# Weight transfers of the first block: single tiles, v weights in four pieces, mixing matrix behind them

## The edit

Tiles 4 to 11 are transferred one by one. The v weights go in four transfers of two k slices each, with a name each, and `Wt` is transferred behind them; its triangular masking on GpSimd is issued in the third group rather than the second. In the first block the v matmuls run by pairs of k slices across the four banks, each pair waiting for its own transfer; the other blocks keep their order. Bytes, matmuls and their results are the same.

```diff
@@ V_group
-        bks = []
-        for q, (ti, _) in enumerate(grp):
-            bk = nbank()
-            bks.append(bk)
-
-            def fn(pe, bk=bk, ti=ti):
-                for k in range(8):
+        bks = [nbank() for _ in grp]
+
+        def vmm(bk, ti, k0, k1):
+            def fn(pe):
+                for k in range(k0, k1):
                     ii = pe.matmul(bk.t[0:P, :], lhsT=hT[B.h][:, k, ti * 128:ti * 128 + P], rhs=wv_bf[:, k, :],
                                    start=(k == 0), stop=(k == 7))
                 return ii
-            op("pe", fn, r=["wv"] + [("hTk", B.h, k) for k in range(8)], w=[bk.res])
+            op("pe", fn, r=[("wv", k // 2) for k in range(k0, k1, 2)] + [("hTk", B.h, k) for k in range(k0, k1)],
+               w=[bk.res])
+        if B.i == 0:
+            for k in range(0, 8, 2):
+                for bk, (ti, _) in zip(bks, grp):
+                    vmm(bk, ti, k, k + 2)
+        for q, (ti, _) in enumerate(grp):
+            bk = bks[q]
+            if B.i > 0:
+                vmm(bk, ti, 0, 8)
             s6i = nxt("st6", 4)
             s6 = st6[s6i]
             op("dve", lambda e, bk=bk, s6=s6: e.bn_stats(out=s6[0:P, :], in_=bk.t[0:P, :]),
@@ transfers ahead of the adaLN matmuls
     for i in range(0, 4):
         win_dma(i)
-    for i in range(4, 8, 2):
-        win_dma(i, 2)
-    load("pool", Wt[:].rearrange("p h t -> p (h t)"), wsT[:, :], "Wt")
-    for i in range(8, 12, 2):
-        win_dma(i, 2)
+    for i in range(4, 12):
+        win_dma(i)
@@ transfers behind them
-    load("pool", wv_bf[:].rearrange("p k c -> p (k c)"), wv_l[:, :], "wv")
+    for q in range(4):
+        load("pool", wv_bf[:, 2 * q:2 * q + 2, :].rearrange("p k c -> p (k c)"), wv_l[:, 1024 * q:1024 * q + 1024],
+             ("wv", q))
+    load("pool", Wt[:].rearrange("p h t -> p (h t)"), wsT[:, :], "Wt")
     prep_load(B1, 0, buf=4, q="pool")
@@ main loop
-            if b == 0 and j == 1:
+            if b == 0 and j == 2:
                 wt_ops()
```

## The computation

```python
def mixer_layer(x, c, conv_buf, w_ada, b_ada, g_norm, w_in, conv_w, g_v, b_v, w_s, b_s, w_out):
    # x: (B, T, D); c: (B, D); conv_buf: (B, CONV_K-1, CONV_CH)
    mod = jax.nn.silu(c) @ w_ada + b_ada                               # (B, 3D)
    shift, scale, gate = jnp.split(mod[:, None, :], 3, axis=-1)
    h = rms_norm(x, g_norm) * (1 + scale) + shift
    p = h @ w_in                                                       # (B, T, 3584)
    h_a, b_a, c_a, z_a, u_b, v_b, z_b = jnp.split(p, splits, axis=-1)  # 512 each
    # group A: short gated convolution (causal depthwise width-3)
    s = c_a * h_a
    ...
    y_a = b_a * conv * jax.nn.silu(z_a)
    # group B: chunked spatial-gating MLP
    v_n = layer_norm(v_b, g_v, b_v)
    y_b = u_b * chunk_spatial_mix(v_n, w_s, b_s) * jax.nn.silu(z_b)    # tril(W_s) per head, chunks of 128
    y = jnp.concatenate([y_a, y_b], axis=-1) @ w_out
    return x + gate * y, new_buf, v_n
```

## The kernel as it stood

| | us |
|---|---|
| time, median of 3 runs (lowest to highest) | 359.27 (358.94 to 360.8) |
| the profiled execution's own time | 360.02 |
| span of its slowest core (all cores) | 358.5 (354.5 to 358.5) |
| TensorE matmuls busy | 295.0 (82% of the span) |
| VectorE / ScalarE / GpSimd busy | 188.6 / 123.3 / 106.0 |
| chain that ended last: TensorE / DMA / VectorE | 58% / 15% / 9% |
| of it the transfer of `wv_bf` | 13% |

### Its profile

One profiled execution on the slowest core, in us unless ns is written; L12 is line 12 of the kernel. 1 busy time (PEld: TensorE's weight loads), 2 busy tenths in 40 slices (PEclk: granted clock), 3 DMA queues, 4 the chain that ended last, 5 costly groups with the idle time before them and its releaser, 6 DMA issues.

```text
span 358.5 us, 5587 instructions; the slowest of 8 cores (354.5 to 358.5 us)
## 1 busy us (share of the span) xinstructions
PE 295.0 (82%) x1792; PEld 152.0 (42%) x1792; DVE 188.6 (53%) x346; ACT 123.3 (34%) x215; POOL 106.0 (30%) x150
## 2 busy tenths in 40 slices
PE   0322498696999999599999999998999999979840
PEld 0212243242444444244445544444655557756410
DVE  0321133345465453735778755666774566847682
ACT  2511122208452224512354634344615234141120
POOL 5370652111331721221225425113321212212310
PEclk9999999989899999899999999999999999999995
DMA  6999999999999911057015343201261102860222
GB/s 147 203 170 169 167 168 179 219 212 186 167 181 162 193 52 60 30 133 250 2 59 176 96 141 129 71 0 66 112 184 53 31 0 93 231 178 0 80 99 117
DMA packets 13564, 44.50 MB, mean 124 GB/s; under 512 B 1760, under 2 KB 2144, under 8 KB 12384
## 3 DMA queue, kind: packets, MB, share of 16 engines
q0 software_dynamic: 6176, 21.24, 33.2%
q1 hardware_dynamic: 7360, 22.91, 20.4%
HBM read 51.02 MB, written 8.85 MB: 167 GB/s over the span
## 4 chain that ended last, share of the span: by engine, by line
PE 58%; DMA 15%; DVE 9%; issue 6%; ACT 6%; POOL 4%; DVEq 0%; POOLq 0%; ACTq 0%
PE pb L466 33%; DMA wv_bf<-wv_l 13%; PE pb L660 11%; PE pb L563 9%; DMA xa<-x_p 2%; PE pb L392 2%; ACT junk L367 2%; DVE ob L679 2%; POOL win_bf L343 1%; PE pb L713 1%; PE pb L612 1%; DVE ob L676 1%; DVE ob L701 1%; DVE ob L677 1%; ACT hT L408 1%
## 5 line engine op out<-in xcount | busy, mean ns | idle before, releaser
L466 PE MATMUL pb<-hT,win_bf 128*128 128x512 bf16 (+3 forms) x960 | 181.0, 347 | 4.2 <-ACT vn_bf L581 1.7
L466 PEld LDWEIGHTS pb<-hT,win_bf 128*128 128x128 bf16 x960 | 93.7, 99 | 84.8 <-issue 11.1
L660 PE MATMUL pb<-wout_bf,yT 128*128 128x512 bf16 (+1 forms) x272 | 61.5, 379 | 1.0 <-POOL yT L632 1.0
L681 ACT ACTIVATE junk<-ob 128x1024 bf16<-128x1024 f32 (+1 forms) x17 | 18.0, 1056 | 80.1 <-DVE ob L679 60.9
L632 POOL TENSOR_TENSOR yT<-tmp,tmp 128x512 bf16<-128x512 f32 (+3 forms) x20 | 23.4, 1170 | 65.0 <-DVE tmp L622 48.2
L526 POOL TENSOR_TENSOR yT<-tmp,tmp 128x512 bf16<-128x512 f32 (+3 forms) x20 | 22.4, 1119 | 60.5 <-DVE tmp L521 43.3
L660 PEld LDWEIGHTS pb<-wout_bf,yT 128*128 128x128 bf16 (+1 forms) x272 | 25.6, 98 | 30.5 <-issue 1.4
L507 DVE SCALAR_TENSOR_TENSOR tmp<-spad,pv,tmp 128x512 f32<-128x512 f32 (+2 forms) x40 | 26.7, 668 | 21.0 <-ACT tmp L500 13.1
L563 PE MATMUL pb<-wv_bf,hT 128*128 128x512 bf16 (+1 forms) x136 | 32.0, 394 | 2.9 <-DMA wv_bf<-wv_l 2.9
L392 PE MATMUL pb<-ident,xn 128*128 128x128 bf16 (+1 forms) x136 | 11.8, 238 | 24.7 <-DVE xn L378 16.9
L603 DVE TENSOR_TENSOR tmp<-pb,tmp 128x512 f32<-128x512 f32 (+3 forms) x20 | 11.9, 596 | 33.5 <-ACT tmp L602 33.3
(11 more groups left out here) (77 smaller groups left out, 231.7 us busy)
## 6 DMA issues: line engine op xcount, KB each, us to landing
y_p<-ob SPq DMA_DIRECT2D x16, 512.0 KB, 2.7
xc<-x_p SPq DMA_DIRECT2D x14, 512.0 KB, 7.2
wada<-wada_l POOLq DMA_DIRECT2D x6, 1024.0 KB, 30.5
xa<-x_p POOLq DMA_DIRECT2D x10, 512.0 KB, 35.4
win_bf<-win_l POOLq DMA_DIRECT2D x10, 512.0 KB, 40.2
xa<-x_p SPq DMA_DIRECT2D x8, 512.0 KB, 5.8
wout_bf<-wout_l POOLq DMA_DIRECT2D x2, 1024.0 KB, 60.6
win_bf<-win_l POOLq DMA_DIRECT2D x4, 256.0 KB, 25.5
```

Of the source, the lines that this page charges most:

```text
L466: ii = pe.matmul(bk.t[:, 0:B.N], lhsT=win_bf[:, m, k, :], rhs=hT[B.h][:, k, 0:B.N], start=(k == 0), stop=(k == 7))
L660: ii = pe.matmul(bk.t[R, :], lhsT=yT[B.y][:, k, ti * 128:ti * 128 + P], rhs=wout_bf[:, n, k, :], start=(k == 0), stop=(k == 7))
L681: op("act", lambda e: e.activation(out=junk[R, :], in_=o[R, :], func=AF.Square, accum_out=st[R, 0:1]), r=[ores], w=[sres, "junk"])
```

## Forecast, written ahead of the run

It took the kernel around the change to be bound by its weight stream, not the TensorE. v ending 6.2 us earlier, less 1.9 us for late statistics, left 4.3; 359.3 - 4.3 gave 355.0 us, range 352.8 to 357.6.

## Measured

Faster: a run takes 1.2% less time than it did.

| | before | after |
|---|---|---|
| time, median (lowest to highest) | 359.28 (358.94 to 360.8) | 355.38 (354.88 to 355.58) |
| ratio after to before | | 0.9881, 95% interval 0.9851 to 0.9911 |
| span of the slowest core (all cores), profiled execution | 358.5 (354.5 to 358.5) | 353.7 (350.4 to 353.7) |
| TensorE matmuls busy | 295.0 | 293.3 |

The prediction was 355.0 us, range 352.8 to 357.6.

A forecast was written before the change was run, and what follows sets the result against it.

The forecast's parts named there:

- The stall goes: In the first block TensorE's 2.89 us wait for the v weights goes; v ends near 71.9, 6.2 us earlier.
- v at full pace: The first block's 32 v matmuls, without the stall, take 6.9 us instead of 8.75.
- The new wait in front of the fourth group: In the first block TensorE waits some 3 us for tiles 12 and 13, landing at 75.6, perhaps with slow clock after.
- The late statistics: Behind the first block's v, the statistics chain starts 3.0 rather than 1.1 us after the last matmul, costing 1.9 us.
- should pass through: The remaining 4.3 us passes through ScalarE's queue, which released the TensorE at 89.60; nothing later waits for the stream.

## Looking back

### Why the prediction was right, and where its sum was lucky

**The main cause.** Some three quarters of the 3.9 us (359.28 to 355.38, ratio 0.9881) come of running the first block's v by k slices, each waiting for its own quarter of the weights. With the slices alone, the tiles still in pairs and the mixing matrix still ahead, the kernel took 356.0 us beside 358.8 for the kernel before (ratio 0.9909, interval 0.9877 to 0.9940). With every transfer as in the change but v in the old tile order it took 358.4 (0.9976, interval 0.9950 to 1.0002). What the other transfers add to the slices is not told from nothing. The v pieces landed by 66.7 us, and v started at 63.9: the first matmuls don't need the last piece. The Trainium skill ("DMA: Bandwidth & Descriptors", section "Why a DMA increments its semaphore by 16 and not by 1") says that only the full count tells that a transfer's data have landed and that a value below it does not tell which bytes have. So one transfer means one wait for the whole, and a separate transfer for each slice is what lets work start early. No run here waits for less than a full count; what the traces show is that four transfers are not enough by themselves: with each tile needing all four, the slowest core waited 2.4 us for the last of them.

**The stall goes.** The prediction let the third group end at 65.0 and v at 71.9. They ended at 63.9 and 70.9 on the slowest core. Right, and 1 us better, since the first 64 matmuls of the block also took less (15.1 against 16.1 us).

**v at full pace.** It expected no slow clock without the stall. Right: v took 7.0 us on all eight cores; before, it took 8.6 to 8.7 on four of them, behind waits of 2.2 to 2.9 us, and 7.0 on the others, three of them behind waits of 1.7 to 2.2.

**The new wait in front of the fourth group (weight tiles 12 to 15).** It expected tiles 12 and 13 at 75.6 and a wait of some 3 us, perhaps with a slow clock behind it, and took nothing off for it. They landed at 74.9, and the waits were 1.9 to 4.0 us. On five of eight cores nothing was the right price. There, as on every core of the kernel before, the second transposes of the group, where ScalarE's queue released the TensorE, started 8.5 us behind the first v eviction. On the other three, which had the longest waits (3.6 to 4.0 us) and a slow burst behind them, they started 9.3 to 9.7 us behind it, 0.7 to 1.1 us later. The slowest core (84.71 against 75.32) is one of these, and its chain of waits goes through tiles 12 and 13. Sending those tiles ahead of the inputs did not win this back: the time was 355.3 us, because one queue carries inputs and weights, and the input tile that was pushed down held up the evictions.

**The late statistics: mis-sized, and its effect mistaken.** The prediction took off 1.9 us because all four banks end together: a start of the statistics chain 3.0 instead of 1.1 us behind v. The 3.0 is the start of the power on GpSimd, and it came true (73.92, with v ended at 70.93). The 1.1 is not the same point: in the kernel before the bank statistics ended there, and the power started 1.6 us behind v (79.67 against 78.09). Like against like the term measures 1.4 us, as it does for the first v eviction, 4.4 us behind v instead of 3.0. And it was not on the path of the slowest core: with v run by slices only for its first half, so that the evictions began 3.1 us behind v, the kernel took 355.36 us, the same, because three cores still waited for tiles 12 and 13 and then ran slowly. The mean core gained 0.9 us by the end of the fourth group, the latest core nothing.

**The step that the sum lacked: slow stretches elsewhere.** The prediction ended with 4.3 us that "should pass through" to the end. On the profiled slowest cores the lead was 7.2 us at the end of v (it had 6.2) and 4.9 at the second transposes, so up to there the errors nearly cancel; the mean core was only 3.0 us ahead (87.3 to 84.3). One step on, at the first mixing matmuls of `GB`, the mean was 4.7 ahead and the slowest core 6.6. The 1.7 us between them are 16 matmuls that took 5.1 to 5.3 us on all eight cores before, and 3.6 on all eight after. Their price was measured by itself: with the 2.5 us wait in front of them filled with idle work, the kernel before took 357.7 instead of 358.9 us (ratio 0.9960, interval 0.9941 to 0.9978). By that measure about a third of the 3.9 us passes through this stretch, if it is worth as much in the changed kernel; the prediction did not name it. On the profiled slowest core 1.2 us went back at the gate matmuls, slow for longer after the same wait of 3.80 us; on the mean core nothing did. Another 0.5 us went by the end, and the spans differ by 4.8. A gain of 1.7 and a loss of 1.2 that the sum did not have, and the two misjudged terms before them, nearly balance: that the forecast came within 0.4 us of the time is luck, while the stall and its removal are not.

Why that stretch vanished is only partly shown. The stretch was slow on all eight cores before, on six of eight with v in the old order, on one of eight with the slices alone, on none after; it is absent when the wait is filled. But in the changed kernel four cores had much the same wait in front of it, 2.2 to 2.5 us, and were not slowed. The Trainium skill ("TensorE: Matmul & The Clock Gate", "What's actually happening") says that the array is throttled by default and recent activity releases it, and that for one kernel the count of slow matmuls varies from run to run. The filled wait agrees with the first. Of the second the traces show only that cores of one execution differ: behind v waits of 2.18 and 2.24 us in the kernel before, one core ran v at full pace and the other did not. Which earlier idle time decides it was not settled.

### What to carry to other kernels

Where a stage waits for one large transfer, split it and look for an order of its matmuls in which the first ones need only the first bytes; the order of the work was worth more here than a finer and shorter queue ahead of it. Price a stall by the wait and by the burst behind it, and look for slow bursts two or three waits further on, where a short one may be on the path of every core. And read all eight cores: a term that moves the mean core, as the earlier statistics did by 0.9 us, is worth nothing if the latest core has another wait in its place.

### What the hardware showed that was not expected

- Short waits can come before a slow burst when none of them seems long, though not always: in the kernel before, waits of 1.0 and 2.45 us with 3.6 us of work between them were followed on every core by 16 matmuls in 5.1 to 5.3 us instead of 3.6. Ten extra matmuls in the second wait gave 3.62 us on every core. In the changed kernel two cores had the same 2.45 us wait there, and the 16 matmuls took 3.62 us.
- A v stall of 2.2 us left one core at full pace (7.0 us) and one at 8.7.
- Moving weights ahead of an input tile delayed work that neither of them feeds: the power of the v statistics, in GpSimd's queue behind the power for that input tile, started at 74.75 us, 0.8 us later than in the changed kernel, on a core where v had ended 0.3 us sooner. In the mean of the eight cores the evictions began 0.5 us later, with v ended 0.3 us sooner.
